# Last feed-forward pieces and final norm over token tiles of 512, 256 and 256, with five blocks scaled on GpSimd

**Trace summary.** The page is one execution under the profiler, slowest core; times in us unless marked ns, Lnnn a source line. Parts: engine busy times, 40 slices in busy tenths (PEclk is TensorE's granted clock), DMA queues, the critical chain, the costliest instruction groups (busy, mean ns, idle before and its releaser), DMA issues.

```text
span 2968.8 us, 44740 instructions
## 1 busy us (share of the span) xinstructions
PE 2838.7 (96%) x15378; PEld 2381.2 (80%) x15378; DVE 2007.5 (68%) x3132; ACT 1001.9 (34%) x1727; POOL 1135.8 (38%) x794
## 2 busy tenths in 40 slices
PE   4999999899999999999998999999798999999998
PEld 2888888677788888899998888888676878888885
DVE  3677675778777777745652666666646877777777
ACT  3211111422222222245421666666613232222223
POOL 1112111126656556300011444454421475565652
PEclk9999999999999999999999999999999999999999
DMA  6322214021111111386586555555650111111111
GB/s 235 114 68 65 86 64 96 22 85 43 50 50 49 56 49 49 114 284 220 175 226 161 150 165 155 142 149 163 204 192 35 43 44 56 49 49 57 49 57 64
DMA packets 194538, 310.63 MB, mean 105 GB/s; under 512 B 71808, under 2 KB 130176, under 8 KB 194432
## 3 DMA queue, kind: packets, MB, share of 16 engines
q1 hardware_dynamic: 194432, 309.22, 33.5%
HBM read 259.87 MB, written 53.22 MB: 105 GB/s over the span
## 4 chain that ended last, share of the span: by engine, by line
PE 85%; DVE 5%; ACT 3%; issue 3%; DMA 2%; POOL 1%; SPq 1%; DVEq 0%; ACTq 0%; POOLq 0%
PE psum L1144 21%; PE psum L998 20%; PE psum L957 17%; PE psum L1330 5%; PE psum L1194 4%; PE psum L1281 4%; PE psum L984 3%; PE psum L1386 2%; PE psum L1205 2%; PE psum L1355 2%; PE psum L1369 2%; DMA o_dram<-o_st_lo 1%; DVE residual L2049 1%; ACT pt_hi L1842 1%; DMA residual<-ctx_t 1%
## 5 line engine op out<-in xcount | busy, mean ns | idle before, releaser
L2049 DVE SCALAR_TENSOR_TENSOR residual<-psum,modulation,residual 128x512 f32<-128x512 f32 x896 | 640.5, 730 | 388.2 <-PE psum L998 384.3
L2593 POOL TENSOR_TENSOR w_lo<-raw,w_hi 128x1024 fp32r<-128x1024 f32 x122 | 306.7, 2522 | 1027.2 <-ACT w_hi L1484 1022.8
L998 PE MATMUL psum<-prod_hi,w_hi 128*128 128x512 f32 x896 | 351.0, 392 | 15.2 <-DVE residual L2049 5.5
L998 PE MATMUL psum<-prod_hi,w_lo 128*128 128x512 f32 x896 | 344.4, 384 | 0.0
L998 PE MATMUL psum<-prod_lo,w_hi 128*128 128x512 f32 x896 | 344.1, 384 | 0.0
L1484 ACT ACTIVATE w_hi<-raw 128x1024 fp32r<-128x1024 f32 x190 | 198.7, 1059 | 422.6 <-PE psum L957 189.2
L2626 POOL TENSOR_TENSOR w_lo<-raw,w_hi 128x512 fp32r<-128x512 f32 x175 | 259.5, 1483 | 209.5 <-ACT w_hi L1636 209.5
L1144 PE MATMUL psum<-act_hi,w_hi 128*128 128x512 f32 x700 | 273.6, 391 | 6.1 <-POOL w_lo L2626 6.0
L1144 PE MATMUL psum<-act_lo,w_hi 128*128 128x512 f32 x700 | 272.7, 390 | 0.0
L1144 PE MATMUL psum<-act_hi,w_lo 128*128 128x512 f32 x700 | 272.6, 389 | 0.0
L2475 DVE TENSOR_TENSOR pt_lo<-psum,pt_hi 128x512 fp32r<-128x512 f32 (+1 forms) x224 | 145.9, 652 | 139.6 <-ACT pt_hi L1842 139.3
(11 more groups left out here) (245 smaller groups left out, 6687.9 us busy)
## 6 DMA issues: line engine op xcount, KB each, us to landing
raw<-ffn_panels SPq DMA_DIRECT2D x198, 512.0 KB, 3.3
raw<-conv_panels SPq DMA_DIRECT2D x32, 512.0 KB, 6.0
rest_in<-mod_rest SPq DMA_DIRECT2D x40, 384.0 KB, 4.1
more_row<-mod_panels SPq DMA_DIRECT2D x48, 256.0 KB, 2.9
mod_raw<-mod_panels SPq DMA_DIRECT2D x22, 512.0 KB, 6.2
k_hi<-k_dram SPq DMA_DIRECT2D x32, 320.0 KB, 5.7
k_lo<-k_dram SPq DMA_DIRECT2D x32, 320.0 KB, 7.3
v_st<-v_dram SPq DMA_DIRECT2D x32, 320.0 KB, 7.1
```

Of the source, the lines that this page charges most:

```text
L998: mm = pe.matmul(psum[:, 6 + r % 2 if bank is None else bank, 0:tn], w[:, s, ob, :], h[:, t0:t0 + tn], start=(n == 0), stop=(n == 2))
L2049: dve.scalar_tensor_tensor(out=residual[:, ob, t0:t0 + tn], in0=psum[:, 6 + r % 2 if bank is None else bank, 0:tn], scalar=modulation[:, g ...
L2593: pool.tensor_tensor(panel(w_lo, s), raw[:, s], panel(w_hi, s), ALU.subtract).then_inc(lo_done[s], 1)
```

**Old kernel.**

| | before |
|---|---|
| median of 3 runs | 2971.53 us (2970.64 to 2972.12) |
| the profiled execution, its time | 2970.57 us |
| the profiled execution, its span | 2968.8 us |
| TensorE busy | 2838.7 us (96%) |
| VectorE busy | 2007.5 us (68%) |
| ScalarE busy | 1001.9 us (34%) |
| GpSimd busy | 1135.8 us (38%) |
| granted TensorE clock, mean | 0.99 |

**Reference program.**

```python
def rmsnorm(x, g):
    x32 = x.astype(jnp.float32)
    y = x32 * lax.rsqrt(jnp.mean(x32 * x32, axis=-1, keepdims=True) + NORM_EPS)
    return y.astype(x.dtype) * g

def swiglu(h, w_in, w_out):
    gate, up = jnp.split(h @ w_in, 2, axis=-1)
    return (jax.nn.silu(gate) * up) @ w_out

# in reference(), for each layer i
        xl = xl + g1 * yl
        xl = xl + g2 * swiglu(modulate(rmsnorm(xl, ffn_norm_g[i]), sh2, sc2), ffn_w_in[i], ffn_w_out[i])
    return rmsnorm(xl, final_norm_g)
```

**Change tried.** The last step's pieces and the final norm run over three token tiles (512, 256, 256) in place of two of 512. Each square has a place of its own, in the space of the activations. TensorE's order of pieces and sums is written out anew, and so is ScalarE's order of squares, copies and roots. The rows of the first tile are copied from PSUM to SBUF by ScalarE; GpSimd multiplies blocks 3 to 7 of that tile by their gains once they are squared, and by the rows once these are copied. VectorE scales the first tile's blocks 0 to 2 and all blocks of the two small tiles. SyncE stores first tile, second, third, in that order. Some semaphores that were used once are merged into shared ones (not shown).

```diff
+        tail_squares, nxt = place("tail_squares", [P, KB, TL], F32, act_at)
+        tail_rows, nxt = place("tail_rows", [P, BANK], F32, nxt)
...
+        TAIL = [(0, BANK), (BANK, TC), (BANK + TC, TC)]
+        TAIL_ROWS, POOL_FINAL = (5, 9, 12), range(3, KB)
...  SyncE
-            for b, (t0, tn) in enumerate(LAT):
+            for kb in range(POOL_FINAL.start):
+                sp.wait_ge(final_done, kb + 1)
+                sp.dma_start(out_t[kb, :, 0:BANK], residual[:, kb, 0:BANK]).then_inc(final_out, 16)
+            for n, kb in enumerate(POOL_FINAL):
+                sp.wait_ge(final_pool, len(POOL_FINAL) + n + 1)
+                sp.dma_start(out_t[kb, :, 0:BANK], residual[:, kb, 0:BANK]).then_inc(final_out, 16)
+            for b, (t0, tn) in enumerate(TAIL[1:]):
                 for kb in range(KB):
-                    sp.wait_ge(final_done, b * KB + kb + 1)
+                    sp.wait_ge(final_done, POOL_FINAL.start + b * KB + kb + 1)
                     sp.dma_start(out_t[kb, :, t0:t0 + tn], residual[:, kb, t0:t0 + tn]).then_inc(final_out, 16)
-            sp.wait_ge(final_out, 16 * KB * len(LAT))
+            sp.wait_ge(final_out, 16 * KB * len(TAIL))
...
         def square_of(n, b, kb, tn):
+            if n == 4:
+                return tail_squares[:, kb, TAIL[b][0]:TAIL[b][0] + tn]
...  TensorE
-            out_last(ffns[1], "ffn1", 2, HIDDEN - 1, LAT, 4, partial_dve, 2 * SEVENS + 7 * (PLAINS[0] - PLAINS[1]),
-                     banks=ENDS_BANKS[1])
-            norm_fold(4, LAT, 1)
-            norm_rows(4, LAT, 1)
+
+            def tail_piece(r):
+
+                m, j, count, banks = ffns[1], HIDDEN - 1, KB * len(LAT), ENDS_BANKS[1]
+                b, ob = divmod(r, KB)
+                bank = banks[r % len(banks)]
+                if r == 0:
+                    pe.wait_ge(lo_done[2], base["ffn1"][2] + j + 1)
+                if ob == 0 and b < len(LAT):
+                    pe.wait_ge(m.lo, len(LAT) * j + b + 1)
+                if r < len(banks) and bank >= 6:
+                    pe.wait_ge(m.added, j * count + bank - 5)
+                elif r < len(banks):
+                    pe.wait_ge(partial_dve, 2 * SEVENS + 7 * (PLAINS[0] - PLAINS[1]))
+                else:
+                    pe.wait_ge(m.added, j * count + 2 + r + 1 - len(banks))
+                out_piece(m, 2, ob, r, j, count, *TAIL[b], bank)
+
+            for r in range(KB * len(TAIL)):
+                tail_piece(r)
+                if r == KB + 3:
+                    norm_half(4, TAIL, 0, 0)
+                elif r == KB + 4:
+                    norm_half(4, TAIL, 0, 1)
+                elif r == 2 * KB:
+                    norm_fold(4, TAIL, 0)
+                elif r == 2 * KB + 2:
+                    norm_half(4, TAIL, 1, 0)
+                elif r == 2 * KB + 6:
+                    norm_rows(4, TAIL, 0)
+                elif r == 2 * KB + 7:
+                    norm_half(4, TAIL, 1, 1)
+                    norm_fold(4, TAIL, 1)
+            norm_half(4, TAIL, 2, 0)
+            norm_rows(4, TAIL, 1)
+            norm_half(4, TAIL, 2, 1)
+            norm_fold(4, TAIL, 2)
+            norm_rows(4, TAIL, 2)
...  ScalarE
-            done_lat = KB * len(LAT)
-            norm(4, LAT, lambda b, kb: act.wait_ge(ffns[1].added, done_lat * (HIDDEN - 1) + KB * b + kb + 3))
+            act.activation(warm[:], eps_col[:], ACT.Sqrt)
+            norm_squares(4, TAIL, 0, range(KB))
+            norm_squares(4, TAIL, 1, range(3))
+            norm_copy(4, TAIL, 0)
+            norm_squares(4, TAIL, 1, range(3, 6))
+            norm_root(4, TAIL, 0)
+            norm_squares(4, TAIL, 1, range(6, KB))
+            norm_squares(4, TAIL, 2, range(3))
+            norm_copy(4, TAIL, 1)
+            norm_squares(4, TAIL, 2, range(3, 5))
+            norm_root(4, TAIL, 1)
+            norm_squares(4, TAIL, 2, range(5, KB))
+            act.wait_ge(norms[4].summed, TAIL_ROWS[0])
+            act.activation(tail_rows[:], psum[:, sum_bank(4, 0), :], ACT.Copy).then_inc(tail_rows_copied, 1)
+            norm_copy(4, TAIL, 2)
+            norm_root(4, TAIL, 2)
...  VectorE
-            add_last(ffns[1], HIDDEN - 1, LAT, gates, 4, KB - 1, banks=ENDS_BANKS[1], start=2)
-
-
-            for b, (t0, tn) in enumerate(LAT):
-                dve.wait_ge(norms[4].summed, ROWS[b])
-                for kb in range(KB):
-                    dve.scalar_tensor_tensor(out=residual[:, kb, t0:t0 + tn], in0=residual[:, kb, t0:t0 + tn],
-                                             scalar=gains[:, 4, kb:kb + 1], in1=psum[:, 3 + b, 0:tn],
-                                             op0=ALU.mult, op1=ALU.mult).then_inc(final_done, 1)
-                    if (b, kb) == (0, 5):
-                        norm_invert(4, LAT, 1)
+
+            def tail_adds(lo, hi):
+
+                m, j, count = ffns[1], HIDDEN - 1, KB * len(LAT)
+                for r in range(lo, hi):
+                    b, ob = divmod(r, KB)
+                    add_piece(m, ob, r, j, count, *TAIL[b], gates, ENDS_BANKS[1][r % len(ENDS_BANKS[1])])
+
+            def final_block(b, kb):
+                t0, tn = TAIL[b]
+                dve.scalar_tensor_tensor(out=residual[:, kb, t0:t0 + tn], in0=residual[:, kb, t0:t0 + tn],
+                                         scalar=gains[:, 4, kb:kb + 1],
+                                         in1=psum[:, 3 + b, 0:tn] if b else tail_rows[:],
+                                         op0=ALU.mult, op1=ALU.mult).then_inc(final_done, 1)
+
+            tail_adds(2, 2 * KB + 4)
+            norm_invert(4, TAIL, 0)
+            tail_adds(2 * KB + 4, 3 * KB)
+            norm_invert(4, TAIL, 1)
+            dve.wait_ge(tail_rows_copied, 1)
+            for kb in range(POOL_FINAL.start):
+                final_block(0, kb)
+            dve.wait_ge(norms[4].summed, TAIL_ROWS[1])
+            for kb in range(KB):
+                final_block(1, kb)
+                if kb == 2:
+                    norm_invert(4, TAIL, 2)
+            dve.wait_ge(norms[4].summed, TAIL_ROWS[2])
+            for kb in range(KB):
+                final_block(2, kb)
...  GpSimd
+            pool.wait_ge(norms[4].squared, KB)
+            for kb in POOL_FINAL:
+                pool.tensor_scalar(residual[:, kb, 0:BANK], residual[:, kb, 0:BANK], gains[:, 4, kb:kb + 1], 1.0,
+                                   ALU.mult, ALU.mult).then_inc(final_pool, 1)
+            pool.wait_ge(tail_rows_copied, 1)
+            pool.wait_ge(final_pool, len(POOL_FINAL))
+            for kb in POOL_FINAL:
+                pool.tensor_tensor(residual[:, kb, 0:BANK], residual[:, kb, 0:BANK], tail_rows[:],
+                                   ALU.mult).then_inc(final_pool, 1)
```

More of the change, by code:

```diff
@@ L164, in trunk @@
         squares, _ = place("squares", [P, SLOTS, BANK], F32, spare)
+        tail_squares, nxt = place("tail_squares", [P, KB, TL], F32, act_at)
+        tail_rows, nxt = place("tail_rows", [P, BANK], F32, nxt)
+        assert nxt <= weight_at
         wo_squares, _ = place("wo_squares", [P, 2 * SLOTS, BANK], F32, scratch_at)
@@ L250, in trunk @@
         silu_done = sem("silu_done")
-        silu_zeroed, fold_step = sem("silu_zeroed"), sem("fold_step")
+        dve_set, fold_step = sem("dve_set"), sem("fold_step")
+        SILU_ZEROED, PADS_ZEROED, SILU_SAVED, CTX_ZEROED = range(1, 5)
         mod_raw_used = sem("mod_raw_used")
@@ L259, in trunk @@
         ctx_out, ctx_in, ctx_back = sem("ctx_out"), sem("ctx_in"), sem("ctx_back")
-        ctx_zeroed, silu_saved = sem("ctx_zeroed"), sem("silu_saved")
         class NormSems:
@@ L281, in trunk @@
         pool_step = sem("pool_step")
-        dve_passed, pool_passed = sem("dve_passed"), sem("pool_passed")
+        passed = sem("passed")
         CONSTS = 7
@@ L304, in trunk @@
         conv, ffns = MixSems("_conv", True), [MixSems("_ffn0", False), MixSems("_ffn1", False)]
-        pads_zeroed = sem("pads_zeroed")
         early_hi, early_lo = sem("early_hi"), sem("early_lo")
@@ L331, in trunk @@
         final_done, final_out = sem("final_done"), sem("final_out")
+        tail_rows_copied, final_pool = sem("tail_rows_copied"), sem("final_pool")
         def wait_lows(engine, m, q):
@@ L1209, in open_ctx_banks @@
             def open_ctx_banks():
-                pe.wait_ge(ctx_zeroed, 1)
+                pe.wait_ge(dve_set, CTX_ZEROED)
                 for bank in CTX_BANKS:
@@ L1475, in _ @@
             act.wait_ge(small_in, 64)
-            act.wait_ge(silu_zeroed, 1)
+            act.wait_ge(dve_set, SILU_ZEROED)
             act.activation(silu_c[:, :, 0:2], cond[:], ACT.Silu).then_inc(silu_done, 1)
@@ L1488, in norm_squares @@
                 for kb in blocks:
-                    if n == 0:
+                    if n == 4:
+                        act.wait_ge(ffns[1].added, KB * len(LAT) * (HIDDEN - 1) + KB * b + kb + 3)
+                    elif n == 0:
                         at_least(act, norms[n].summed, SUMS * b - 1 + 2 * (kb // SLOTS))
```

(22 more changed lines are left out.)

**Outcome.** The edit hardly moved the run time (+0.14%).

| | before | after |
|---|---|---|
| median | 2971.54 us (20 runs) | 2975.94 us (20 runs) |
| ratio of the runs | 1 | 1.0014, 95% interval 1.0008 to 1.0020 |
| span of the profiled execution | 2968.8 us | 2975.1 us |
| first piece of the last step | 2934.33 us | 2935.42 us |
| tail: from there to the end of the span | 34.5 us | 39.7 us |

The kernel became about 4.4 us slower by the medians, 0.15%. Single runs of the same kernel lie up to 8 us apart here. The tail is what the change acts on, so the last six lines are counted from the first piece of the last step (line 998 before, 1011 after), which leaves out what differs earlier: of the 6.3 us between the two spans 1.1 us arose ahead of that piece, where the computation is the same, and 5.2 us behind it.

What follows compares the result with a forecast made beforehand. The end of the run was taken to bound the kernel: last add 2952.5, row copy 2956.5, GpSimd 6.7, stores 5.3, landing 2, giving 2970.5 us (+1.7). With 2 us for collision, less overlap, about +2.5: 2974.0 us, range 2969.5 to 2977.5.

Steps and rivals of the forecast that it cites:

- GpSimd's five blocks: GpSimd's products on the first tile: 1.35 us each at the mean, 6.7 us for five, ending at 2963.2 us.
- the reading of the path: End of the run: SyncE's sixteen later stores, issued in order, stand behind GpSimd's five; landing at 2970.5 us.
- a tail of 19 us: End of the run: faster by over 0.2% would need 6 us out of it, which nothing gives; chance 0.02.
- The last add: VectorE's last add of a piece, before the last square: expected at about 2952.5 us, against 2950.1 before.
- the longer adds: VectorE's sixteen 256-wide adds at 0.478 us, 7.6 us against 6.0: up to 1.6 us more before the last square.
- The start of the scaling: VectorE's three and GpSimd's five blocks of the first tile both begin at the row copy, 2956.5 us.
- the row copy: ScalarE's copy of the first tile's rows, behind the last tile's squares: put at 2956.5 us.
- the sixteen stores: SyncE's later stores, behind GpSimd's blocks: 16 x 0.332 = 5.3 us, last issue about 2968.5 us, landing 2 us later.
- The collision: GpSimd and VectorE in each other's way while scaling: 2 us more, less what overlaps.
- the forecast's chain without the lump: Last add, row copy, GpSimd's blocks and stores in sequence: end at 2970.5 us, 1.7 us over the old end.

**Why the prediction came near, and which steps missed.**

The main cause: the share of the first tile given to GpSimd. VectorE and GpSimd hold each other up, so the first tile's blocks, which are first in the order of the stores, are ready late, and the sixteen half-size stores, 0.49 us apart, stand behind them (with the change, behind GpSimd's last block). With GpSimd's five blocks given back to VectorE, and the first tile's rows read from PSUM, 3.0 us of the 5.2 us that the end of the run had grown by came back (the tail, from the last step's first piece to the end, took 36.7 us; 39.7 with the change, 34.5 before), and the kernel took 1.0001 times the time of before (0.9992 to 1.0010). Part of the 3.0 is that VectorE no longer waited for the copy of the rows to SBUF and began the first tile 0.8 us sooner. With VectorE also beginning the first tile as soon as its rows were there, the profiled execution was shorter by 1.6 us more (35.0 us); the timed runs do not resolve this step (1.0003, 0.9994 to 1.0012). The last 0.6 us are not resolved further; in that kernel VectorE ended as early as before, and the last small store was still issued 0.9 us later.

Even that kernel is not faster than before. With three tiles the last add ended 18.9 us behind the first piece, and 15.7 before, so VectorE began to scale at 18.8 us, where the kernel before, waiting for its rows, began at 18.7: the wait that the change took away was filled by the later adds.

Point by point, against a forecast of 2974.0 us (range 2969.5 to 2977.5) and a measured 2975.94:

- **The direction and the reading of the path held.** I put the end behind GpSimd's last block and a row of stores that SyncE issues in order, and said that a tail of 19 us behind the last add gives no 6 us. The time rose by 4.4 us where I had 2.5.
- **The last add came later than I had it.** I reckoned 2952.5 us, 2.4 us later than before, though the longer adds that I counted give at most 1.6. In the tail it came 3.1 us later, and the add itself had waited 0.40 us for TensorE's piece.
- **The start of the scaling agreed in part by luck.** I put the row copy at 2956.5 us, behind the last tile's squares on ScalarE; it ran from 2956.57 to 2957.15, in an execution whose tail began 1.1 us later than the one before. In the tail it thus came 1.0 us sooner than forecast. The copy itself, 0.58 us, I had left out. The rows had been in PSUM since 2953.4.
- **GpSimd's five blocks** I took at 1.35 us each, 6.7 us; they took 7.61. One took 1.27 us while VectorE was idle (the first block, in a variant that copied the rows 3.1 us sooner); beside VectorE's blocks up to 1.82.
- **The term that was mis-sized is the sixteen stores.** I took 0.332 us each, 5.3 us, from stores that the scaling of a 512-token block had spaced 0.66 us apart. Issued back to back they took 0.45 us each and came 0.49 us apart: 7.9 us. That is 2.6 us more, in the one stretch that nothing hides. The step that failed is the use of an issue time from a spaced row for a dense one. The size of the stores is not the reason: in that variant the 256 KB stores, back to back, took 0.44 us or more each as well.
- **The collision I put at 2 us, as a lump at the end of the sum**, of which the total of +2.5 us counts 0.8, a share that no row gave. VectorE lost 2.0 us on two of its three blocks (1.75 us for 0.75) and 1.9 us on two small multiplications (2.37 for 0.48), but VectorE was done 2.7 us before the last store was issued. The collision matters as it delays the blocks that are first in the order of the stores, and GpSimd's own. The Trainium skill, "SBUF — State Buffer", section "Who interferes with whom", says that a VectorE instruction with two SBUF inputs contends with a GpSimd instruction that reads SBUF, and one with at most one SBUF input, outside the two-port modes, does not; the traces agree, with 1.75 us against 0.75 where the rows were read from SBUF, and an unchanged 0.465 us where they were read from PSUM. The two small multiplications, of one SBUF block by a column, were slowed all the same, which fits that rule only if they ran in such a mode; no run here shows that they did.

Counted in the tail, the forecast's chain without the lump came to 36.2 us. The stores add 2.6 us to it, GpSimd's blocks 0.9, the copy and the wait behind it 0.7, the issue of GpSimd's last store 0.4; the earlier start takes off 1.0. That is about the 39.7 us measured, so the number came as near as it did because one miss was in the other direction and the lump stood for part of the rest.

Two remedies that the first trace suggests did not work, and a third worked in part. With the rows copied 3.1 us sooner the end moved by +0.3 us (39.9). With VectorE's three blocks pulled forward as well it stayed at 39.7: they then took 5.09 us, the inversion of the second tile behind them 2.31 in place of 0.48, and the small stores, gated by the second tile's blocks, began 1.7 us sooner than after the change but took 9.7 us, as they also had to wait for the third tile's rows. With a second engine issuing half of the small stores 1.6 us came back (38.1), and then the DMA engines were busy throughout at about 340 GB/s, where one engine's small stores gave 260 and the large ones 370 to 390. With the early copy and the second issuing engine together the tail was 38.8 us. The Trainium skill, "DMA: Bandwidth & Descriptors", section "Issuing engines are not separate DMA queues", says that DMAs begun from several engines run on the same DMA engines and that this saves only the time to initiate them, as a rule small beside the transfer. The trace agrees with the first part, as two issuing engines filled the DMA engines and still gave less than the large stores of one; that time was not small here: the issue, 0.45 us, was longer than 128 KB at 340 GB/s, 0.39 us.

What is shown: that GpSimd's share, with the copy that goes with it, costs 3.0 us of the tail as placed here, and the durations beside each other. The timed ratios carry it: 1.0012 to 1.0018 for the five kernels with GpSimd's share (the change and four variants of it), 1.0001 and 1.0003 for the two without. The finer steps rest on the tails of one execution each: 1.6 us from the second issuing engine, and 1.6 us from the early start without GpSimd and nothing with it. What stays open is how the 3.0 us split between the copy, the collision and the place of GpSimd's blocks in the order of the stores. With the rows copied early GpSimd was done 1.2 us ahead of VectorE's third block and no store waited for it, and the tail was as long as ever: there the collision and the dense issue are what is left to explain it. A kernel in which GpSimd keeps its blocks and VectorE reads the rows of its three from PSUM would take away VectorE's part of the collision on these blocks; it was not run, nor were two issuing engines without GpSimd's share.

**What to carry to other kernels.**

Before work is moved to GpSimd at the end of a kernel, look at what VectorE runs beside it: in a trace a collision shows as the same instruction at two durations. Here it struck the blocks with both inputs in SBUF (0.75 and 1.75 us) and the small multiplications of one SBUF block by a column (0.28 and up to 1.30 us), and not the blocks that read their rows from PSUM. And count the stores behind the last computation as a stage of its own: splitting the second tile in two took the stores from 16 to 24, and their spacing when issued densely is to be read from a dense stretch, not from one where the computation spaced them.

**What was not expected of the hardware.**

A store's issue on SyncE took 332 ns when stores were 0.66 us apart and 440 to 460 ns in the sixteen small ones back to back, and up to 1.04 us when SyncE and ScalarE both issued and the DMA engines were full (the rows copied early and two issuing engines). 1 KB per partition moved at about 260 GB/s from one issuing engine and 340 from two, where 2 KB per partition moved at 370 to 390. A VectorE multiplication of 512 columns by rows in SBUF took 0.75 us when it started just ahead of GpSimd and 1.75 us when it met GpSimd's product; both engines were slowed, GpSimd from 1.27 to as much as 1.82 us.
